# Index stage of a sparse-attention layer: one stream of score chunks, cached products at fixed places in it, another place for a score buffer, two key tiles fewer in the search

**Trace summary.** One profiled execution on the slowest core, in us unless ns is written; L12 is line 12 of the kernel. 1 busy time (PEld: TensorE's weight loads), 2 busy tenths in 40 slices (PEclk: granted clock), 3 DMA queues, 4 the chain that ended last, 5 costly groups with the idle time before them and its releaser, 6 DMA issues.

```text
span 1021.0 us, 11394 instructions
## 1 busy us (share of the span) xinstructions
PE 918.9 (90%) x3952; PEld 508.5 (50%) x3952; DVE 690.4 (68%) x1532; ACT 348.6 (34%) x750; POOL 84.4 (8%) x89
## 2 busy tenths in 40 slices
PE   3999999999988679999969898797697889999998
PEld 2866666664332236666534244453465555445432
DVE  4218999998587788888898888956587564332101
ACT  6311101101344568888600000313855363321000
POOL 0120112001133000000000000001011010310000
PEclk9899999999999979999989799798799799999999
DMA  8272011213255050020030000005021111321111
GB/s 298 92 206 27 1 47 39 84 47 119 83 167 168 16 177 30 1 83 1 0 103 32 11 31 1 1 1 214 21 64 52 32 35 39 124 83 41 64 63 43
DMA packets 35459, 69.90 MB, mean 68 GB/s; under 512 B 9625, under 2 KB 12097, under 8 KB 35393
## 3 DMA queue, kind: packets, MB, share of 16 engines
q1 hardware_dynamic: 28233, 43.99, 13.3%
q0 software_dynamic: 7168, 25.17, 7.6%
HBM read 58.52 MB, written 11.11 MB: 68 GB/s over the span
## 4 chain that ended last, share of the span: by engine, by line
PE 78%; DVE 13%; ACT 3%; issue 3%; DMA 1%; SPq 1%; DVEq 0%; POOL 0%; ACTq 0%; POOLq 0%
PE ps L529 74%; PE ps L532 5%; DVE SC L1392 2%; DVE ct L1314 1%; DMA xn<-in_x_prompt 1%; DVE pv L1570 1%; ACT PTs L1018 1%; DVE eqm L1420 1%; ACT uT L1191 1%; DVE LB L1571 1%; DVE uT L1776 0%; ACT relu L1122 0%; ACT sqj L1031 0%; DVE junk L1420 0%; DVE zN L1594 0%
## 5 line engine op out<-in xcount | busy, mean ns | idle before, releaser
L529 PE MATMUL ps<-xT,W 128*128 128x344 f32 x960 | 286.9, 457 | 0.0
L529 PEld LDWEIGHTS ps<-xT,W 128*128 128x128 f32 x960 | 180.9, 191 | 90.8 <-issue 3.5
L529 PE MATMUL ps<-W,xT 128*128 128x512 f32 (+3 forms) x576 | 224.8, 546 | 0.0
L1340 DVE SCALAR_TENSOR_TENSOR ctmp<-uT,chw,ctmp 128x1024 f32<-128x1024 f32 x116 | 153.0, 1319 | 4.0
L529 PEld LDWEIGHTS ps<-W,xT 128*128 128x128 f32 (+1 forms) x576 | 95.8, 188 | 114.4 <-issue 113.8
L1159 ACT ACTIVATE sgj<-SC,cand,sense 128x1024 bf16<-128x1024 f32 (+2 forms) x96 | 104.4, 1088 | 25.8 <-DVE cand L1474 20.8
L1018 ACT ACTIVATE PTs<-ps 128x512 f32<-128x512 f32 (+3 forms) x96 | 43.0, 483 | 128.2 <-PE ps L532 123.5
L1807 DVE TENSOR_TENSOR ps<-ps,TP 128x256 f32<-128x256 f32 (+1 forms) x64 | 26.4, 412 | 69.4 <-PE ps L529 69.0
L1204 ACT ACTIVATE nsq<-ps 128x512 f32<-128x512 f32 (+1 forms) x18 | 10.7, 596 | 163.2 <-DVE nss L1583 115.8
L532 PE MATMUL ps<-Cc,Pm 128*128 128x128 f32 x288 | 47.3, 304 | 17.6 <-ACT PTs L1018 17.0
L529 PE MATMUL ps<-W,uT 128*128 128x512 f32 x128 | 60.1, 613 | 0.0
(11 more groups left out here) (309 smaller groups left out, 1007.6 us busy)
## 6 DMA issues: line engine op xcount, KB each, us to landing
W<-in_w_in SPq DMA_DIRECT2D x8, 2048.0 KB, 8.9
xn<-in_x_prompt SPq DMA_DIRECT2D x8, 512.0 KB, 7.7
W<-in_w_out SPq DMA_DIRECT2D x1, 4096.0 KB, 13.7
resid<-in_x_prompt SPq DMA_DIRECT2D x16, 256.0 KB
out<-resid SPq DMA_DIRECT2D x16, 256.0 KB
out<-V SPq DMA_DIRECT2D x8, 256.0 KB
out<-zN SPq DMA_DIRECT2D x8, 256.0 KB, 2.0
bias_rows<-tprow SPq DMA_DIRECT2D x1, 1536.0 KB
```

The costliest lines, as they stand in the source:

```text
L529: return nc.tensor.matmul(out, lhsT, rhs, start=start, stop=stop)
L1340: ins = vec.scalar_tensor_tensor(conv[:, c, :] if j == CW - 1 else acc_, src, chw[:, c, j:j + 1], acc_, ALU.mult, ALU.add)
```

**Old kernel.**

| what | us |
|---|---|
| median of three runs | 1021.0 |
| the profiled execution | 1022.88 |
| its span | 1021.0 |
| TensorE busy in the span | 918.9 (90%) |
| VectorE busy in the span | 690.4 (68%) |
| chain that ended last: TensorE / VectorE | 78% / 13% |
| index stage, from 264 to 364 us: TensorE / VectorE / ScalarE busy | 77.59 / 77.27 / 49.60 |
| search, from 364 to 516 us: TensorE / VectorE / ScalarE busy | 148.41 / 129.46 / 117.67 |

**Computes.**

```python
z = rms_norm(x) @ w_in                        # columns for q, k, v, gates, qi, ki, wi, GLU
s = einsum('thd,ld->thl', qi, ki) * 64**-0.5  # index scores, 8 heads of 64
score = einsum('th,thl->tl', wi * 8**-0.5, relu(s))
score = where(k_pos <= q_pos, score, -inf)
_, idx = top_k(score, 256)                    # prompt rows; decode rows do the same over the cache
k, v = rms_norm(zk), zv                       # gathered at idx and attended
```

**Patch.** The stage is no longer cut into slots. On TensorE five tiles of v come first, with cached products 0 and 1 in between; then the chunks form one stream. Cached products 2 to 7 stand behind chunks 1, 7, 13, 19, 25 and 31; the VectorE transposes that feed them stand ahead of chunks 0, 6, 12, 18, 24 and 30. The half tiles of v 5, 6 and 7 stand between groups of six chunks. The second score buffer moves to the region of the conv gate, so VectorE no longer waits for its stores ahead of the last eight chunks (ScalarE does, ahead of the first gate piece). Of the tiles of k, two and not four are projected beside the search; the other two follow it.

```diff
-    sc16 = [sb("sc16a", ..., rKV), sb("sc16b", ..., rSC + 12800)]
+    sc16 = [sb("sc16a", ..., rKV), sb("sc16b", ..., rGC)]
...
+    V_AHEAD = 5
+    TURN_AT = {2 + 6 * j: 2 + j for j in range(6)}
+    TURN_BEFORE = {6 * j: 2 + j for j in range(6)}
...
-    K_EARLY = 4
+    K_EARLY = 2
...
# TensorE
-        for s in range(SLOTS):
...
+        for t in range(V_AHEAD):
+            natural("v", t, 2)
+            if t == 0:
                 own_score()
+            if t == 1:
+                cached(0)
+        cached(1)
+        def stream(lo, hi):
+            for n in range(lo, hi):
                 index_scores(n)
+                if n + 1 in TURN_AT:
+                    cached(TURN_AT[n + 1])
+        done = [0]
+        def half_turn():
+            stream(done[0], done[0] + 6)
+            done[0] += 6
+        stream(0, 2)
+        done[0] = 2
+        for t in range(V_AHEAD, NT):
+            natural("v", t, 2, half_turn)      # half_turn in the middle of the tile
+            half_turn()
+        stream(done[0], len(CHUNKS))
...
# ScalarE
+                if m == 0:
+                    act.wait_ge(scd_out[1], 128)
                 piece_out(g, m, gcT[:, m // 3, a:a + n], sT[:, 3], ACT.Silu)
...
+        for n in range(len(CHUNKS)):
+            index_relu(n)
+            if n + 1 in TURN_AT:
+                cached_out(TURN_AT[n + 1])
+            t = V_AHEAD + (n - 7) // 12
+            if n % 12 == 7 and t < NT:
+                evacuate("v", t)
...
# VectorE
-            if (i, hp, a) == (NT - 1, 0, 0):
-                v.wait_ge(scd_out[1], 128)
...
+        for n in range(len(CHUNKS)):
+            if n in TURN_BEFORE:
+                cached_turn(TURN_BEFORE[n])
+            weighted(n)
```

More of the change, by code:

```diff
@@ L215, in build @@
     relu = sb("relu", [P, 4, 512], F32, rTP)
-    sc16 = [sb("sc16a", [16, 32, 2, 16], F32, rKV), sb("sc16b", [16, 32, 2, 16], F32, rSC + 12800)]
+    sc16 = [sb("sc16a", [16, 32, 2, 16], F32, rKV), sb("sc16b", [16, 32, 2, 16], F32, rGC)]
     uT = sb("uT", [P, 4, CW - 1 + SEQ], F32, rU)
@@ L713, in index_scores @@
                 mm(pt(("ix", n, e))[:, 0:width(n)], qiT[r, hp, i * P:(i + 1) * P], kiT[r, a:a + width(n)]).then_inc(plan.fill_sem(("ix", n, e)), 1)
-        for s in range(SLOTS):
[L716 to L726, removed]
-                own_score()
-            for n in cached_in(s)[:1]:
-                cached(n)
-            for n in two:
-                index_scores(n)
-            for n in cached_in(s)[1:]:
-                cached(n)
+        for t in range(V_AHEAD):
+            natural("v", t, 2)
+            if t == 0:
+                own_score()
+            if t == 1:
[3 more added lines that the diff above has]
+            for n in range(lo, hi):
+                index_scores(n)
+                if n + 1 in TURN_AT:
[10 more added lines that the diff above has]
+        stream(done[0], len(CHUNKS))
         for g, m in STAGE_UNITS:
@@ L1138, in evacuate @@
                 a, n = piece_rows(m)
+                if m == 0:
+                    act.wait_ge(scd_out[1], 128)
                 piece_out(g, m, gcT[:, m // 3, a:a + n], sT[:, 3], ACT.Silu)
[L1142 to L1153, removed]
+        for t in range(V_AHEAD):
+            evacuate("v", t)
+            if t == 1:
+                cached_out(0)
+        cached_out(1)
+        for n in range(len(CHUNKS)):
[4 more added lines that the diff above has]
+            if n % 12 == 7 and t < NT:
+                evacuate("v", t)
         ev = EVACUATED_EARLY
```

**After the run.** The edit cost 1.6% of the run time.

The changed kernel took 1037.81 us (median of four runs, 1036.89 to 1038.79), against 1020.87 us before (1017.45 to 1022.96): a ratio of 1.0158, 95% interval 1.0115 to 1.0201. It is slower, by 16.9 us between the medians. The profiled execution has a span of 1035.1 us, against 1021.0, 14.1 us more; the other 2.8 us lie within the spread of the executions before the change.

What follows compares the result with a forecast made beforehand. VectorE was taken as the index stage's longest chain, TensorE as the search's bound. About 25 us of new waits against 13 before gave +12 us, the k tiles near 0: 1033 us predicted, 1018 to 1048.

Steps and rivals of the forecast that it cites:

- the longest chain of the index stage: Index stage, VectorE: six turns of transposes at 4.62 us and 80 weighted additions of about 0.85 us each at full width.
- half a tile of v: TensorE after each turn's transposes: 3.70 us still ahead of the next chunk, after the product's last quarter and the weighing.
- 25 us of new waits: Index stage, VectorE: idles some 4 us a turn over six turns, near 5 at the last.
- 13 us of old ones: Index stage, VectorE: waits removed, 5.61 us on score-buffer stores and about 2.5 us ahead of several turns.
- the way from the end of the transposes to the next addition: Each turn: last product quarter about 0.5 us, weighing 1.02, half tile 3.70, next chunk about 0.9, relu 0.52; near 7 us.
- VectorE's work in hand: Behind each turn's transposes: two chunks of additions, 2.6 to 3.4 us.
- near 5: Last turn of the index stage: VectorE idles near 5 us, with its second weighing, against some 4 at other turns.
- The two tiles of k: Search and behind it: 14 us of TensorE work moves, TensorE bounds either way, small waits about balance; near 0.
- the store's part: Index stage: VectorE's wait of 5.61 us on the stores of the second score buffer goes away.
- The strongest way to the other side: Turns: TensorE stays far enough ahead, no new wait appears, only old ones go; 1008 us; chance of faster 0.16.
- The lower TensorE clock that the top of the range allowed for: TensorE gets a lower clock after longer idling; held by the top of the range, 1048 us.

**Why the prediction was right.**

**The bound.** The prediction said that VectorE, with its transposes and 80 weighted additions, is the longest chain of the index stage and that its waits are what a new order can change. The second half is borne out: VectorE is busy 77.20 us in the stage before and 76.68 us after, while the stage grew from 99.82 to 114.10 us. The growth of 14.28 us is the whole of the 14.1 us between the profiled spans. The first half is not shown: TensorE was busy as long in the stage before, 77.91 us, and the chain that ended last there goes back and forth between the two (51% of it on TensorE, 28% on VectorE's transposes and additions), so it is the hand-over between them that sets the length.

**The main cause: half a tile of v behind every cached product.** The prediction said that TensorE would stand idle during each turn's transposes and then, with VectorE waiting, still have the end of the cached product, the weighing and half a tile of v (3.70 us) ahead of the next scores. That is what the traces show: six waits of VectorE behind the turns, 4.11 to 5.03 us each and 6.88 us at the last, 30.5 us with a small one, where the kernel before had waits of 15.2 us. What shows the half tile to be the main part is a run of the changed kernel in which each half tile of v stands ahead of the cached product, with all other work and order the same: VectorE's waits fell from 30.5 to 12.1 us, the stage from 114.10 to 95.76 us, and the kernel took 1011.1 us and not 1037.8, less than the 1021 us before the change. TensorE's clock does not explain it: at the second turn it was granted in full, 1.00, in both kernels, and the wait fell from 4.11 to 1.09 us. The cached product still stood two chunks behind its transposes there, so its place explains at most the 12.1 us that were left; the larger part, 18.3 us, came from what was put behind it.

The sequence behind this is plain from the timelines: each engine takes its list in order. The Trainium skill says so too (PSUM — Partial Sum Buffer, Engine vs sequencer instructions): VectorE's and ScalarE's queues are strictly first in, first out, and matrix products start and complete in program order. The traces agree: at 280.15 us, after the change, TensorE stood 2.09 us at the cached product with half a tile of v behind it that needed nothing from VectorE; with that half tile put ahead it ran at once, from 279.51 us.

**A size that was off.** The sum took 25 us of new waits for 13 us of old ones, +12; measured were 30.5 for 15.2, +15.3, and +14.28 in the stage. The step from there to 16.9 us between the medians was in no term: the executions before the change spread over 5.5 us, and the changed kernel's lie above 1036.8. The mis-sized term is the way from the end of the transposes to the next addition, taken as near 7 us (its terms add up to 6.6). At the second turn it was 7.4 us (285.4 to 292.78): product and weighing took 2.0 us behind the transposes, where about 1.5 had been counted, and the first scores and their relu 1.8, where 1.4 had been counted. VectorE's work in hand, taken as 2.6 to 3.4 us, was 2.4 to 3.3. At the last turn the second weighing waited 1.49 us for ScalarE, and VectorE's wait was 6.88 us and not near 5.

**The two tiles of k.** The prediction said near 0, since TensorE is full in the search either way. With four tiles of k beside the search again, all else as changed, the kernel took 1037.8 us, the same. The mechanism is in the trace: with two tiles the last sum of the search came 1.8 us later than before though the search began 14.2 us later, and VectorE then waited 11.68 us for a product that stood behind the two tiles. From the start of the search to a product late in the projections of k and q, for which TensorE waits 9.1 us in every trace, the times are 280.81 us before, 280.23 after and 279.95 with four tiles in the changed order.

**The gain that was hoped for.** The waits that the change aimed at did go: the one of 5.61 us on the store of the score buffer and three of about 2.5 us ahead of transposes. The prediction counted them as 13 us won. For the store's part that is not borne out: with the buffer's new place alone, the kernel before took 1014.8 us, a ratio of 0.9943 with an interval of 0.9909 to 0.9978, but its stage was only 0.7 us shorter (99.14 against 99.82 us), with a wait of 3.22 us left at the same place for scores of TensorE. Of that, 1.4 us go with the clock: the cached product ahead of those scores took 3.30 us at a granted clock of 0.57, and 1.94 at 1.00 before. The difference between the two spans lies almost all far behind the stage, in work that the buffer does not touch.

**Other terms.** The strongest way to the other side, that TensorE would stay far enough ahead, failed at the cached product: TensorE stands there for the transposes with only two chunks finished ahead (2.4 to 3.3 us of VectorE's work), against 7.1 us and more from the end of the transposes to the next addition. The lower TensorE clock that the top of the range allowed for did not come in the profiled execution: the granted clock of the stage was 0.95 before and after. It did in the run with four tiles of k, whose stage has the same order: at 0.94 it took 116.21 us.

**What to carry to other kernels.**

When two engines hand work back and forth, ask of every instruction that depends on nothing whether it stands in the slack ahead of a wait or behind it: the same 3.70 us half tile cost VectorE time behind the cached product, and ahead of it none at five of six turns, where TensorE would have stood idle. At the first, where it would not, part of the cost stayed (a wait of 2.87 us against 4.52). For each hand-over add up what the producer still has in its list behind the awaited event, and compare it with the work that the buffers hold for the consumer; here it was 7.4 us against 3.3. Of a gap that comes back every turn the Trainium skill says that it can mean there is not enough SBUF or PSUM for the next tile (Perfetto Trace Analysis, Optimization Strategy). Here, with the same buffers, the order alone took away 18.3 of 30.5 us.

**What had not been expected.**

The order with the half tile of v ahead of the cached product won 26.7 us between the medians, though its stage is only 18.3 us shorter. Most of the rest goes with TensorE's clock, far behind the change. The same instructions, from the late product for which TensorE waits 9.1 us to the end, took 376.68 us before and 377.20 us after the change, at a granted clock of 0.93 and 0.92, but 372.04, 372.61 and 372.58 us with the half tile ahead, with four tiles of k, and with the buffer moved alone, at 0.94. The view of busy time by stretch shows where, for the kernel before and for the one with the half tile ahead (stretch, length, busy time of TensorE, its weight loads, VectorE, ScalarE and GpSimd, then the granted clock, the DMA share and GB/s):

```profile
644.32:744.32 100.00, 82.54 (x370) 46.63 (x372) 66.70 (x179) 42.52 (x69) 6.02 (x6) 0.85 0.19 68
```
```profile
637.56:737.56 100.00, 83.48 (x405) 47.21 (x406) 68.63 (x184) 44.48 (x72) 7.01 (x7) 0.89 0.19 68
```

In the first 100 us, right behind TensorE's wait of 9.1 us, the granted clock was 0.85 before the change and 0.89 with the half tile ahead: less of that stretch was at 1.2 GHz, the lower of the clock's two levels, and more at 2.4. Another 2.5 us lie ahead of that wait, behind the search: from 541.72 to 657.90 us the changed kernel took 116.18 us, at 0.89, and with the half tile ahead the same work took 113.68 us, at 0.92. Which clock an execution gets was not traced to a cause.

The executions of one kernel show the same step. With the half tile ahead four took 1010.5 to 1011.5 us, at a mean granted clock of 0.954 to 0.956, and two 1016.4 and 1016.5, at 0.950; with four tiles of k one took 1031.7, at 0.952, and four 1037.2 to 1038.5, at 0.941 to 0.944. All four of the changed kernel lie at 1036.9 to 1038.8. Set against the two of 1016.4 and 1016.5 us, that leaves some 21 us for the place of the half tile and not 26.7, an estimate, since no trace was taken of those two. So some 5 us between two medians can come from the clock alone, and a cause is better read from the stretch in which it acts.
